# Tile 0's attention units beside the last gate chunk's products, and its branch, output and query steps two units sooner

## The chip, the cores and the metric

One core of a Trainium2 chip runs one launch. The metric is device microseconds of that launch. TensorE (PE) multiplies matrices, VectorE (DVE) reduces and combines, ScalarE (ACT) evaluates functions and copies, GpSimd (POOL) works elementwise and issues gathers, SyncE (SP) issues the transfers. Each engine works through its own queue in order and waits on semaphores for the others.

## The reference, cut to what matters

A decoder layer over 512 tokens and 16 meta tokens, width 1024. The tokens are handled in four tiles of 128 (tile 0 to 3).

```
proj = rms_norm(h) @ w_in           # ak av bk bv ik iw iq | gate logits | aq bq | gate logits
a: 4 heads, each p = softmax(q1 k1) - lam * softmax(q2 k2);  out_a = rms_norm(p @ av) * 0.8
b: index scores pick 128 keys per query; 8 heads of softmax over those keys; out_b = p @ bv
h += (sigmoid(ga) * (out_a @ w_branch_a) + sigmoid(gb) * (out_b @ w_branch_b)) @ w_out
h += peer(rms_norm(h))              # queries, top 16 of product keys, 16384 experts
```

Attention is causal, so tile 0 sees the 16 meta keys and its own 128, tile 1 sees 272 keys, and so on. The choice of keys for b is made in rounds: each round takes the eight largest index scores of every query and removes them, 16 rounds for 128 keys.

## The kernel before, in words

**The projection** (`project`) is one block of all engines. It goes through ten chunks of columns (`CHUNKS`): ak, av, small, iq, gate, gate, aq, bq, gate, gate. Each chunk comes in two halves of the contraction, and each half goes over the tiles; one tile of one half is a slot (`SLOTS`, 86 of them, the last chunk has 78 to 85). A slot is 12 products of 128x512 on TensorE (lines 781 to 783). What other engines do beside it is placed by slot numbers: `EVACUATE` says in which slot ScalarE takes a finished step out of its bank (line 694 for gates), `TURN` when TensorE transposes a rotated step. VectorE's index sums, its rounds for tiles 0 and 1 (`index_best`, lines 509 and 510) and their masks also lie in this block; the last eight rounds of tile 1 follow the last rotation. GpSimd subtracts the high part of each weight piece (line 406).

**Attention and routing** (`mix_and_route`) is the next block; it begins when all engines have ended the first. Its order is one list of 48 units (`ALL_UNITS`): tile by tile, four a-units and eight b-units. A loop over steps runs on every engine, and in step n TensorE makes the scores of unit n (line 1173; b-units in pairs), turns the probabilities of unit n-2 (line 1207) and multiplies those of unit n-3 with the values (line 1229). VectorE takes the maximum of unit n (line 1716) and combines an a-unit (lines 1723 to 1728); ScalarE takes the exponentials (line 1499) and copies turned probabilities (line 1473). The a-units of tiles 1 and 2 also carry index scores for the next tile, and the b-units of tile 1 carry VectorE's 16 rounds for tile 2, spread over the eight heads:

```
ROUNDS_OF_UNIT = (4, 3, 1, 4, 4, 0, 0, 0)
```

**The side work of a tile** hangs on the steps of the next tile. `phase_of(step, t)` is step - 12 (t + 1), and each phase is a constant:

```
TURN_OUTS, BRANCH_B, BRANCH_A, TURN_MIXED, OUT_LEFT, OUT_RIGHT = 3, 4, 5, 6, 7, 8
SQUARES, ROOTS, TURN_HN, QUERY_LEFT, QUERY_RIGHT, TURN_Q = 9, 10, 11, 12, 13, 14
```

`beside(step)` on TensorE turns the outputs (line 1247), multiplies by the branch weights (line 1265), turns the gated sum (line 1271), multiplies by w_out (line 1278), turns the normalized row, multiplies by the query weights and turns the queries. VectorE gates the branches (line 1769), adds the output to the residual stream one step after each half (line 1790), makes the mean of squares at ROOTS (line 1793), and at TURN_HN the inverse root and the normalized row (lines 235 to 238 and 1798), for which TensorE waits. ScalarE squares the stream at SQUARES (line 1518) and takes the root at ROOTS (line 1522); the root of out_a's norm is taken at step 12 t + 10 (line 1507), and VectorE's `sub_squares` and `sub_norm` of out_a lie at steps 12 t + 8 and 12 t + 11. Within a step VectorE's order is: maxima, `beside`, read of a finished output, index sums, combination, rounds.

SP loads the branch, output and query weights in twelve pieces per tile through four slots (`load_piece`): the first four at the block's start, each later one when the product that used its slot is done. The four loads of the first columns of experts wait for the last tile's scores. After the last tile come the experts' columns and their sums, which fill the rest of the time.

Of the kernel before, what the change touches and what calls it, by code (L numbers as in the profile page):

```python
# [28 lines left out]
P = 128  # L29
# [88 lines left out]
assert INDEX_SLOTS[-1] < TURN[IQ_STEPS[-1] + 1]  # L118
ROUNDS = TOPK // 8
ROUNDS_BETWEEN = 2  # L120

# [21 lines left out]
def place_shared(nc, m):  # L143
# [40 lines left out]
    m.bkT = sb("bkT", [P, KEYS])  # L184
    m.ikT = sb("ikT", [P, KEYS])
    at[0] = m.columns_at + 12 * 4 * KEYS
    m.av = sb("av", [P, NT + 1, WIDE])
# [5 lines left out]
    m.free2 = at[0]  # L193
    m.psum = nc.alloc_psum_tensor("psum", [P, 8 * 512], F32)


# [45 lines left out]
def project(nc, m, d):  # L242
# [16 lines left out]
    first_score = [unheld(f"first_score{i}", [P, INDEX_KEYS[i]]) for i in range(INDEXED)]  # L259
    first_maxima = unheld("first_maxima", [P, ROUNDS, 8])  # L260
    index = placer(nc, m.iqT_at)
    m.first_bias = [index(f"first_bias{i}", [P, INDEX_KEYS[i]], BF16) for i in range(INDEXED)]
# [53 lines left out]
    first_added = nc.alloc_semaphore("first_added")  # L316
    first_done = nc.alloc_semaphore("first_done")

    def relus_of(k):
# [38 lines left out]
    with nc.Block() as block:  # L358
# [52 lines left out]
        def _(dve):  # L411
# [99 lines left out]

            def index_mask(i):
# [5 lines left out]
                step(nc.vector.tensor_copy(m.first_bias[i][:], out[:]))  # L518

            def index_sums():  # L520
# [20 lines left out]
                index_best(0, (len(INDEX_GROUPS) - 1) * ROUNDS_BETWEEN, ROUNDS)  # L541
                index_mask(0)
                index_best(1, 0, ROUNDS // 2)

            roots = 0
            dve.wait_ge(values_zeroed, 1)
            for q, n in enumerate(ROT_STEPS):
# [52 lines left out]
                rotate_in_bank(oh, xh, cg[0:r, i], sg[0:r, i], HEAD // 2, q).then_inc(rotated, 1)  # L600
            index_best(1, ROUNDS // 2, ROUNDS)
            index_mask(1)

        @block.scalar
        def _(act):
# [59 lines left out]
            def evacuate(n):  # L665
# [26 lines left out]
                else:  # L692
                    g = CHUNKS[:c].count("gate")
                    nc.scalar.activation(gates_of(m, i, 4 * g, 4), ps.rearrange("p (c w) -> p c w", c=4), ACT.Sigmoid,
                                         scale=inv_x[0:r, i:i + 1]).then_inc(evacuated, 1)

            for slot in range(LAST_SLOT):
                if slot == LAM_SLOT:
                    act.wait_ge(lam_dots, 1)
                    nc.scalar.activation(lam2[:], lam2[:], ACT.Exp).then_inc(lam_exps, 1)  # L700
                if slot < len(SLOTS):
                    c, _, piece, i = SLOTS[slot]
                    n = c * PIECES + piece
                    if i == 0 and 1 <= n < N_PIECES - 1:
                        split_weights(n + 1)
                for n in range(len(STEPS)):
                    if EVACUATE[n] == slot:
                        evacuate(n)
                for q in range(len(TURN)):
                    if TURN[q] + 1 == slot:  # L710
                        turn_out(q)
                for k, (tile, lo, hi, per_bank) in enumerate(INDEX_GROUPS):
                    if INDEX_SLOTS[k] + 1 == slot:
                        act.wait_ge(first_scored, k + 1)
                        if k >= 4:
                            act.wait_ge(first_added, k - 1)
                        nc.scalar.activation(relus_of(k).rearrange("p (b h) k -> p b (h k)", b=2), index_scores(k), ACT.Relu
                                             ).then_inc(first_used, 1)

        @block.tensor  # L720
        def _(pe):
# [14 lines left out]
            def turn(q):  # L736
# [12 lines left out]
                last.then_inc(turned, 1)  # L749

            turn_x(0)
            turn_x(1)
            for slot in range(LAST_SLOT):
                if 1 <= slot < NT - 1:
                    turn_x(slot + 2)
                if slot < len(SLOTS):
# [7 lines left out]
                    if part == 0 and n >= 6:  # L764
                        if STEPS[n - 6][1] in IN_BANK:
                            pe.wait_ge(rotated, ROT_STEPS.index(n - 6) + 1)
                        else:
                            pe.wait_ge(evacuated, TAKEN_BY_ACT[n - 6])
                    w = width_of(piece)
# [40 lines left out]
def keys_of(i):  # L810
    return META + (i + 1) * P
# [143 lines left out]
def mix_and_route(nc, m, d):  # L955
# [96 lines left out]
             "extra_ready extra_spread_out extra_known extra_used extra_act extra_summed extra_added").split()  # L1052
    s = {n: nc.alloc_semaphore("m_" + n) for n in names}
    w_loaded = [nc.alloc_semaphore(f"piece_loaded{k}") for k in range(W_SLOTS)]
# [8 lines left out]
    turned_weights = bank(m, 3)[:, 0:GATE_PARTS * P].rearrange("p (t a) -> p t a", a=GATE_PARTS)  # L1063

    def unit(i, kind, h):
        return i * UNITS + (h if kind == "a" else A_HEADS + h)
# [6 lines left out]
    def phase_of(step, t):  # L1073
        return step - UNITS * (t + 1)

# [10 lines left out]
    with nc.Block() as block:  # L1086
# [65 lines left out]
        def _(pe):  # L1152
# [84 lines left out]
            def turn_outs(t):  # L1237

                if t >= 1:
                    pe.wait_ge(s["qT_ready"], t)  # L1240
                for k, src in enumerate((out_b, out_a)):
                    if k == 0:
# [3 lines left out]
                    for c in range(4):  # L1246
                        last = nc.tensor.transpose(bank(m, SIDE + k)[:, c * P:(c + 1) * P],
                                                   src[:, t % 2, c * P:(c + 1) * P], m.ident[:])
                    last.then_inc(s["outs_turned"], 1)
# [156 lines left out]

            for step in range(LAST_STEP + 1):
                if step < len(ALL_UNITS):
# [3 lines left out]
                    elif h % 2 == 0:  # L1412
                        scores_in_halves([(i, kind, h, 0), (i, kind, h + 1, 0)])
                if 2 <= step < len(ALL_UNITS) + 2:
                    turn(*ALL_UNITS[step - 2])
                if 3 <= step < len(ALL_UNITS) + 3:
                    value(*ALL_UNITS[step - 3])
# [39 lines left out]
        def _(act):  # L1457
# [115 lines left out]

            for step in range(LAST_STEP + 2):
                early = (NT - 1) * UNITS + 2 <= step < len(ALL_UNITS) + 2
                if 2 <= step < len(ALL_UNITS) + 2:
                    turn_out(*ALL_UNITS[step - 2])
# [102 lines left out]
        def _(dve):  # L1680
            link = chain(dve, s["dve_order"])

            def rounds(i, first, n):
# [47 lines left out]
            def read_a(i):  # L1731

                dve.wait_ge(s["valued"], unit(i, "a", A_HEADS - 1) + 1)
                if i >= 2:
                    dve.wait_ge(s["outs_turned"], 2 * (i - 1))
                nc.vector.tensor_tensor(out_a[:, i % 2].rearrange("p (h w) -> p h w", h=A_HEADS),
                                        bank(m, VALUE_BANK).rearrange("p (h w) -> p h w", h=A_HEADS),
                                        bcast(recip[:, 0:A_HEADS], 2, P), ALU.mult).then_inc(s["a_read"], 1)

            def read_b(i):  # L1740
                dve.wait_ge(s["scores_used"], SCORE[(i, "b", B_HEADS - 1, 0)] + 1)
                link(nc.vector.reciprocal(recip[:, A_HEADS:], total[:, 2 * A_HEADS:]))
                dve.wait_ge(s["valued"], unit(i, "b", B_HEADS - 1) + 1)
                nc.vector.tensor_tensor(out_b[:, i % 2].rearrange("p (h w) -> p h w", h=B_HEADS),
                                        bank(m, VALUE_BANK).rearrange("p (h w) -> p h w", h=B_HEADS),
                                        bcast(recip[:, A_HEADS:], 2, HEAD), ALU.mult).then_inc(s["b_read"], 1)

            def sub_squares(t):

                a = out_a[:, t % 2]  # L1750
                dve.wait_ge(s["a_read"], t + 1)
# [4 lines left out]
            def sub_norm(t):  # L1756

                dve.wait_ge(s["sub_root_ready"], t + 1)
                inverse_root(nc, link, sub_inv[:], sub_root[:], sub_ms[:])
                a3 = out_a[:, t % 2].rearrange("p (h w) -> p h w", h=A_HEADS)  # L1760
                link(nc.vector.tensor_tensor(a3, a3, bcast(sub_inv[:], 2, P), ALU.mult))
# [256 lines left out]

            for i in range(INDEXED):
                nc.vector.tensor_copy(bias[:, i, 0:keys_of(i)], m.first_bias[i][:]).then_inc(s["bias_ready"], 1)  # L2020
            extra_dotted = 0
            for step in range(LAST_STEP + 2):
                i, kind, h = ALL_UNITS[step] if step < len(ALL_UNITS) else (NT, "a", step - len(ALL_UNITS))
# [11 lines left out]
                if i == NT:  # L2035
                    chosen_beside(step)
                if kind == "a" and h == 2 and i >= 1:
                    read_b(i - 1)
# [401 lines left out]
```

## Time and profile before

| what | value |
|---|---|
| median of 3 runs | 1714.75 us (1709.83 to 1715.69) |
| the profiled execution's own time | 1711.36 us |
| its span | 1709.6 us, 27691 instructions |
| busy share PE / DVE / ACT / POOL | 96% / 80% / 40% / 43% |
| projection, up to its last product | about 266 us |
| tile 0's units | about 267 to 284.5 us |
| tile 1's units | about 284.5 to 349 us |

The span is what the profile covers; the own time is that execution's device time. Matmul ends are modelled, so a busy PE is not a PE at its peak; PE time is read from one start to the next. The clock is TensorE's granted clock as a share of 2.4 GHz, so 0.50 is its 1.2 GHz level.

### The profile page before, as it was taken

How to read it: one execution, taken by the hardware profiler on the slowest of the kernel's cores; microseconds unless marked ns; L12 is line 12 of the kernel's file. 1: busy time of each engine (PE TensorE's matmuls, PEld its weight loads, DVE VectorE, ACT ScalarE, POOL GpSimd, SP SyncE). 2: the span in 40 equal slices, each digit the busy share in tenths (PEclk: the TensorE clock that was granted, in tenths of full speed). 3: DMA queues.
4: the chain of work that ended last, by engine and by line, in shares of the span. 5: the costliest groups of instructions: out<-in, count | busy, mean ns of one | idle time of the engine just before them, and what ended most of it. 6: DMA issues, size and time to landing. Idle time of an engine off the chain costs nothing.

```text
span 1709.6 us, 27691 instructions
## 1 busy us (share of the span) xinstructions
PE 1638.1 (96%) x10085; PEld 1453.4 (85%) x10089; DVE 1360.0 (80%) x3104; ACT 684.3 (40%) x1020; POOL 737.0 (43%) x539
## 2 busy tenths in 40 slices
PE   7999998989889999999999999999999999999998
PEld 6777886565656678989999999988999999999998
DVE  5684964758678879999999941995799988889886
ACT  4333335141323333336545643653343333333332
POOL 4243430000000578968777876778454222222220
PEclk9999998999999999999999999999999999999999
DMA  4132313535343899979998999999999999999993
GB/s 169 45 99 75 99 50 124 170 126 172 127 166 129 311 404 327 366 257 329 333 359 274 325 374 358 334 323 380 361 396 369 343 351 340 358 344 351 355 349 128
DMA packets 163401, 455.07 MB, mean 266 GB/s; under 512 B 16336, under 2 KB 50768, under 8 KB 159968
## 3 DMA queue, kind: packets, MB, share of 16 engines
q1 hardware_dynamic: 117040, 285.85, 47.1%
q0 software_dynamic: 46080, 167.79, 26.9%
q8 instruction: 61, 1.00, 0.2%
q14 instruction: 44, 0.36, 0.1%
q10 hardware_dynamic: 176, 0.07, 0.0%
HBM read 413.80 MB, written 39.85 MB: 265 GB/s over the span
## 4 chain that ended last, share of the span: by engine, by line
PE 61%; DVE 11%; DMA 5%; ACT 3%; POOL 2%; issue 2%; SPq 0%; DVEq 0%; ACTq 0%
PE psum L2244 27%; PE psum L1278 7%; PE psum L1354 6%; PE psum L1355 5%; PE psum L1356 5%; PE psum L1265 3%; DMA u<-in_u 3%; PE psum L1383 2%; PE psum L1173 2%; DVE hot L2014 2%; DVE psum L1892 2%; DVE rows_sb L1843 1%; POOL ul L1639 1%; DVE hot L2011 1%; DMA w<-act_mat 1%
## 5 line engine op out<-in xcount | busy, mean ns | idle before, releaser
L1639 POOL TENSOR_TENSOR ul<-u,uh 128x1024 fp32r<-128x1024 f32 x128 | 309.0, 2418 | 355.7 <-ACT uh L1546 354.1
L1354 PE MATMUL psum<-split,uh 128*128 128x352 f32 x1024 | 344.7, 337 | 11.2 <-POOL ul L1639 9.5
L1355 PE MATMUL psum<-split,uh 128*128 128x352 f32 x1024 | 332.2, 324 | 0.0
L1356 PE MATMUL psum<-split,ul 128*128 128x352 f32 x1024 | 331.5, 324 | 0.0
L2244 PE MATMUL psum<-wh,vl 128*128 128x352 f32 x1024 | 328.1, 320 | 0.0
L2217 POOL DMA_INDIRECT v_row<-in_v,tri x128 | 143.6, 1122 | 320.1 <-DVE mixed L2316 311.2
L1354 PEld LDWEIGHTS psum<-split,uh 128*128 128x128 f32 x1024 | 193.9, 189 | 18.3 <-POOL ul L1639 14.7
L1546 ACT CAST uh<-u 128x1024 fp32r<-128x1024 f32 x128 | 133.9, 1047 | 187.3 <-DMA u<-in_u 187.2
L1355 PEld LDWEIGHTS psum<-split,uh 128*128 128x128 f32 x1024 | 194.2, 190 | 1.4 <-issue 1.4
L1356 PEld LDWEIGHTS psum<-split,ul 128*128 128x128 f32 x1024 | 194.0, 190 | 0.0
L2244 PEld LDWEIGHTS psum<-wh,vl 128*128 128x128 f32 x1024 | 192.1, 188 | 0.0
L2244 PE MATMUL psum<-wh,vh_first 128*128 128x352 f32 x512 | 166.0, 324 | 1.9 <-DVE wl L2302 1.3
L2244 PE MATMUL psum<-wh,vh_second 128*128 128x352 f32 x512 | 165.9, 324 | 0.0
L2244 PE MATMUL psum<-wl,vh_first 128*128 128x352 f32 x512 | 165.1, 322 | 0.0
L2244 PE MATMUL psum<-wl,vh_second 128*128 128x352 f32 x512 | 164.7, 322 | 0.0
L2316 DVE SCALAR_TENSOR_TENSOR mixed<-v_row,w,mixed 128x1024 f32<-128x1024 f32 x127 | 162.3, 1278 | 0.5 <-DVE mixed L2316 0.5
L406 POOL TENSOR_TENSOR wlo<-wraw,whi 128x512 fp32r<-128x512 f32 (+1 forms) x80 | 98.2, 1260 | 149.4 <-ACT whi L614 149.4
L781 PE MATMUL psum<-whi,xTh 128*128 128x512 f32 (+1 forms) x344 | 134.9, 392 | 6.7 <-DVE rot L482 4.8
L783 PE MATMUL psum<-whi,xTl 128*128 128x512 f32 (+1 forms) x344 | 131.8, 383 | 0.0
L782 PE MATMUL psum<-wlo,xTh 128*128 128x512 f32 (+1 forms) x344 | 131.6, 383 | 0.0
L1843 DVE SCALAR_TENSOR_TENSOR rows_sb<-rows_sb,psum 128x1024 f32<-128x1024 f32 x86 | 104.5, 1217 | 27.7 <-DMA rows_sb<-in_u_rows,tri 27.6
L2277 ACT CAST vh_second<-v 128x1024 fp32r<-128x1024 f32 x64 | 67.3, 1052 | 128.7 <-PE psum L2244 88.3
(348 smaller groups left out, 3239.1 us busy)
## 6 DMA issues: line engine op xcount, KB each, us to landing
u<-in_u SPq DMA_DIRECT2D x128, 512.0 KB, 7.2
v<-in_v SPq DMA_DIRECT2D x64, 1024.0 KB, 5.4
act_mat<-act_w SPq DMA_DIRECT2D x128, 176.0 KB, 7.1
w<-act_mat SPq DMA_DIRECT2D x64, 352.0 KB, 9.6
wraw<-in_w_wide SPq DMA_DIRECT2D x18, 1024.0 KB, 5.1
w_low<-in_w_branch_b SPq DMA_DIRECT2D x8, 1024.0 KB, 5.3
w_high<-in_w_branch_a SPq DMA_DIRECT2D x8, 1024.0 KB, 5.4
w_low<-in_w_out SPq DMA_DIRECT2D x8, 1024.0 KB, 5.3
```

Source lines behind the costliest of these rows:

```text
L781: nc.tensor.matmul(ps, xh, wh, start=(part == 0 and k == 0), stop=False)
L782: nc.tensor.matmul(ps, xh, wl, start=False, stop=False)
L783: last = nc.tensor.matmul(ps, xl, wh, start=False, stop=(part == PIECES - 1 and k == PK - 1))
L1354: nc.tensor.matmul(out, high[:, c], dense_x[0][:, c], start=(c == 0), stop=False)
L1355: nc.tensor.matmul(out, high[:, c], dense_x[1][:, c], start=False, stop=False)
L1356: last = nc.tensor.matmul(out, low[:, c], dense_x[0][:, c], start=False, stop=(c == DC - 1))
L1546: nc.scalar.copy(uh[:, n % UH_COLS], u[:, n % U_COLS]).then_inc(s["u_high"], 1)
L1639: nc.gpsimd.tensor_tensor(ul[:, n % U_COLS], u[:, n % U_COLS], uh[:, n % UH_COLS].bitcast(F32), ALU.subtract).then_inc(s["u_low"], 1)
L1843: nc.vector.scalar_tensor_tensor(ring[k % U_RING], ring[k % U_RING], 1.0, hn0, ALU.mult, ALU.mult, accum_out=dots[:, k:k + 1]).then_inc(s[ ...
L2217: nc.gpsimd.indirect_dma_start(out=rows_sb[k % V_RING][:], out_offset=None, in_=d.v.rearrange("i j n -> (i j) n"), in_offset=bass.Indirect ...
L2244: mm = nc.tensor.matmul(bank(m, c)[:, 0:WIDTH], lhs, rhs, start=first and k == 0 and p == 0, stop=final and p == 2)
L2316: nc.vector.scalar_tensor_tensor(mixed0[:], rows_sb[n % V_RING][:], m.w0[:, n:n + 1], mixed0[:], ALU.mult, ALU.add).then_inc(s["mixed"], 1)
```

## The change

Tile 0's twelve units leave the loop of the second block, which now begins at step 12. They are put into the last gate chunk of the projection, two units to a slot: one in the middle of a slot's products and one behind them (`beside_products`). VectorE, ScalarE and TensorE have their own small versions of scores, maximum, exponentials, combination, turn, copy and value for them. Their scores go to banks 2, 3, 7 and 0 and then to 2 and 3 in turn; turns use bank 4 and values bank 1. Tile 1's last eight rounds are spread one to a unit over units 4 to 11; out_a's squares, root and norm and both output reads of tile 0 lie in the chunk, and the outputs are kept in `first_out`. ScalarE's evacuations of the last chunk come one slot later. In the second block `phase_of` is larger by two for tile 0, so its side work stands at steps 13 to 24. Nothing else of the second block's order is changed; `ROUNDS_OF_UNIT` is as it was.

```diff
-    EVACUATE.append(max([_at] + EVACUATE[-1:]))
+    EVACUATE.append(max([_at + (_c == len(CHUNKS) - 1)] + EVACUATE[-1:]))
...
+FIRST_SQUARES_AT, FIRST_ROOT_AT, FIRST_NORM_AT = 11, 12, 14
+FIRST_ROUNDS_AT = (4, 5, 6, 7, 8, 9, 10, 11)
+FIRST_SCORE_BANKS = [2, 3, 7, 0] + [2, 3] * (FIRST_SCORES // 2 - 2)
...
-            index_best(1, ROUNDS // 2, ROUNDS)
-            index_mask(1)
...
+            def combine_first(h):
+                dve.wait_ge(m.sem["scores_used"], 2 * h + 2)
...
+                nc.vector.scalar_tensor_tensor(probs[:, at], probs[:, at + 1], ratio[:, h:h + 1], probs[:, at],
+                                               ALU.mult, ALU.add).then_inc(m.sem["combined"], 1)
...
+            for x in range(FIRST_UNITS + 4):
+                if x < FIRST_UNITS:
+                    for n in scores_of_first(x):
+                        max_of_first(n)
...
+                if x < A_HEADS:
+                    combine_first(x)
+                if x in FIRST_ROUNDS_AT:
+                    r = ROUNDS // 2 + FIRST_ROUNDS_AT.index(x)
+                    index_best(1, r, r + 1)
...
+            def score_first(u):
...
+                    if group == 2:
+                        pe.wait_ge(m.sem["scores_used"], k + 1)
+                    elif group >= 3:
+                        pe.wait_ge(m.sem["scores_used"], 2 * (group - 1) + k + 1)
...
+            def beside_products(x):
+                if 2 <= x < FIRST_UNITS + 2:
+                    turn_first(x - 2)
+                if 3 <= x < FIRST_UNITS + 3:
+                    value_first(x - 3)
+                if x < A_HEADS or x < FIRST_UNITS and (x - A_HEADS) % 2 == 0:
+                    score_first(x)
...
+                        if k == PK // 2 - 1 and slot >= FIRST_SLOT:
+                            beside_products(2 * (slot - FIRST_SLOT))
                     last.then_inc(multiplied, 1)
+                    if slot >= FIRST_SLOT:
+                        beside_products(2 * (slot - FIRST_SLOT) + 1)
...
+FIRST_SOONER = 2
...
-        return step - UNITS * (t + 1)
+        return step - UNITS * (t + 1) + (FIRST_SOONER if t == 0 else 0)
...
-            for step in range(LAST_STEP + 1):
+            for step in range(UNITS, LAST_STEP + 1):
...
-                    if step == UNITS * t + ROOTS:
+                    if t >= 1 and step == UNITS * t + ROOTS:
```

## Rows read from the trace of the kernel before

**Rows 1.** Busy times by stretch (length, PE, PEld, DVE, ACT, POOL; clock; DMA share, GB/s).
```profile
243.45:265.84 22.39, 22.39 (x97) 17.82 (x95) 2.07 (x7) 4.56 (x5) 5.04 (x4) 1.00 0.00 0
267.00:284.50 17.50, 15.30 (x105) 11.59 (x105) 9.63 (x38) 10.95 (x41) 0.00 (x0) 0.80 0.81 301
284.50:300.09 15.59, 13.21 (x109) 11.44 (x109) 12.13 (x34) 11.54 (x34) 0.00 (x0) 0.89 0.01 2
340.99:348.67 7.68, 6.64 (x70) 6.03 (x68) 4.18 (x15) 6.76 (x15) 0.00 (x0) 1.00 0.57 197
348.67:377.58 28.91, 25.19 (x135) 15.84 (x134) 14.89 (x32) 9.15 (x23) 0.00 (x0) 1.00 0.41 146
```

**Rows 2.** TensorE's timeline in the projection (start, us): index scores between products.
```profile
152.21 0.39 PE L783 MATMUL psum<-whi,xTl 128*128 128x512 f32 x1
...
152.53 0.52 PE L797 MATMUL psum<-ikT,iqT 64*128 64x144 f32 x4
...
153.32 0.40 PE L782 MATMUL psum<-wlo,xTh 128*128 128x512 f32 x1
```

**Rows 3.** TensorE's timeline: a pair of b scores, its masks, a turn, a value.
```profile
282.24 0.52 PE L1173 MATMUL psum<-bkT,abqT 64*128 64x144 f32 x4
...
282.69 0.30 PE L1182 MATMUL psum<-bias,ident_b 128*128 128x144 bf16 x2
...
282.83 0.38 PE L1207 MATMUL psum<-ident,probs 128*128 128x128 f32 x2
...
283.05 0.56 PE L1229 MATMUL psum<-bv,pT 128*128 128x64 f32 x4
```

**Rows 4.** VectorE's timeline in tile 0's a-units: two maxima in a row.
```profile
269.91 0.52 DVE L1716 TENSOR_REDUCE nmax<-psum 128x1 f32<-128x144 f32 x2
...
271.97 0.52 DVE L1716 TENSOR_REDUCE nmax<-psum 128x1 f32<-128x144 f32 x2
```

**Rows 5.** Timeline of ScalarE and TensorE at tile 1's start.
```profile
284.01 1.28 ACT L1507 ACT_TABLE_LOAD   x1
...
285.79 1.28 ACT L1499 ACT_TABLE_LOAD   x1
...
293.08 0.96 PE L1173 MATMUL psum<-akT,abqT 64*128 64x256 f32 x8
...
296.21 0.83 PE L1173 MATMUL psum<-akT,abqT 64*128 64x256 f32 x8 [0.34 <-ACT probs L1499]
```

**Rows 6.** Timeline of GpSimd and VectorE, 222 to 228 us.
```profile
222.66 5.04 POOL L406 TENSOR_TENSOR wlo<-wraw,whi 128x512 fp32r<-128x512 f32 x4 [7.15 <-ACT whi L614]
...
226.76 0.97 DVE L236 TENSOR_TENSOR root<-inv 128x8 f32<-128x8 f32 x1
```

**Rows 7.** Timeline of TensorE and VectorE, 334 to 348 us.
```profile
334.06 7.09 PE L1278 MATMUL psum<-w_high,mixedT 128*128 128x512 f32 x16
...
334.23 0.69 DVE L1752 TENSOR_TENSOR sub_sq<-out_a 128x512 f32<-128x512 f32 x1
...
335.75 0.57 DVE L1687 MAX8 maxima<-score 128x8 f32<-128x400 f32 x1
...
340.87 0.44 DVE L1716 TENSOR_REDUCE nmax<-psum 128x1 f32<-128x272 f32 x1
...
343.11 0.44 DVE L1716 TENSOR_REDUCE nmax<-psum 128x1 f32<-128x272 f32 x1 [1.21 <-PE psum L1182]
...
346.06 0.16 DVE L235 RECIPROCAL inv_r<-root_r 128x1 f32<-128x1 f32 x1 [2.02 <-ACT root_r L1522]
...
347.65 1.09 PE L1271 MATMUL psum<-ident,row 128*128 128x128 f32 x8 [1.00 <-DVE row L1798]
```

**Rows 8.** Busy times by stretch, tile 3's turned row (columns as in rows 1).
```profile
534.00:536.00 2.00, 0.44 (x5) 0.30 (x5) 1.71 (x4) 2.00 (x5) 0.00 (x0) 0.98 0.00 0
536.00:538.00 2.00, 2.00 (x15) 2.00 (x16) 0.00 (x0) 0.57 (x2) 0.00 (x0) 0.50 0.00 0
```

**Rows 9.** TensorE's timeline: the transposes in the second of these.
```profile
536.98 1.92 PE L1271 MATMUL psum<-ident,row 128*128 128x128 f32 x8
```

More of the change, by code:

```diff
@@ L119 @@
 ROUNDS = TOPK // 8
+FIRST_SLOT = SLOTS.index((len(CHUNKS) - 1, CHUNKS[-1], 0, 0))
+FIRST_UNITS = A_HEADS + B_HEADS
+FIRST_KEYS = META + P
+FIRST_TURN_BANK, FIRST_VALUE_BANK = 4, 1
+FIRST_SCORES = 2 * A_HEADS + B_HEADS
+FIRST_SQUARES_AT, FIRST_ROOT_AT, FIRST_NORM_AT = 11, 12, 14
+FIRST_ROUNDS_AT = (4, 5, 6, 7, 8, 9, 10, 11)
+assert len(FIRST_ROUNDS_AT) == ROUNDS // 2 and FIRST_UNITS + 3 <= 2 * (len(SLOTS) - FIRST_SLOT)
+FIRST_SCORE_BANKS = [2, 3, 7, 0] + [2, 3] * (FIRST_SCORES // 2 - 2)
+SCORES_AT_7_AND_0 = 2
+FIRST_TURN_BANK_OF, FIRST_VALUE_BANK_OF = ([n for n in range(len(STEPS)) if STEP_BANKS[n % 6] == b][-1]
+                                           for b in (FIRST_TURN_BANK, FIRST_VALUE_BANK))
 ROUNDS_BETWEEN = 2
@@ L317, in project, with scores_of_first, first_score_bank, probs_of_first @@
     first_done = nc.alloc_semaphore("first_done")
+    def scores_of_first(u):
+        return [2 * u, 2 * u + 1] if u < A_HEADS else [A_HEADS + u]
+    def first_score_bank(n):
+        return bank(m, FIRST_SCORE_BANKS[n])[:, 0:FIRST_KEYS]
+    def probs_of_first(u):
+        return 2 * (u % 2) if u < A_HEADS else (u - A_HEADS) % 4
+    def halves_of(slot):
+        return range(2 * (slot - FIRST_SLOT), 2 * (slot - FIRST_SLOT) + 2) if slot >= FIRST_SLOT else ()
     def relus_of(k):
@@ L517, in index_mask @@
                 step(nc.vector.tensor_tensor(own, own, m.tri_b[:], ALU.add))
-                step(nc.vector.tensor_copy(m.first_bias[i][:], out[:]))
+                last = nc.vector.tensor_copy(m.first_bias[i][:], out[:])
+                if announced is None:
+                    step(last)
+                else:
+                    last.then_inc(announced, 1)
             def index_sums():
@@ L695, in evacuate, with copy_first, exp_first @@
                                          scale=inv_x[0:r, i:i + 1]).then_inc(evacuated, 1)
+            def copy_first(u):
+                act.wait_ge(m.sem["p_turned"], u + 1)
+                if u >= 2:
+                    act.wait_ge(m.sem["valued"], u - 1)
+                nc.scalar.copy(pT[:, u % 2], bank(m, FIRST_TURN_BANK)[:, 0:2 * P]).then_inc(m.sem["pT_ready"], 1)
+            def exp_first(n, u):
+                act.wait_ge(m.sem["max_ready"], n + 1)
+                before = max([w for w in range(u) if probs_of_first(w) // 2 == probs_of_first(u) // 2
+                              and (w < A_HEADS or u < A_HEADS or probs_of_first(w) == probs_of_first(u))], default=-1)
+                if before >= 0:
+                    act.wait_ge(m.sem["p_turned"], before + 1)
+                at = probs_of_first(u) + (n % 2 if u < A_HEADS else 0)
+                nc.scalar.activation(probs[:, at], first_score_bank(n), ACT.Exp, bias=nmax[:, n:n + 1],
+                                     accum_out=total[:, n:n + 1]).then_inc(m.sem["scores_used"], 1)
             for slot in range(LAST_SLOT):
@@ L706, in _ @@
                 for n in range(len(STEPS)):
-                    if EVACUATE[n] == slot:
+                    if EVACUATE[n] == slot and STEPS[n][0] < len(CHUNKS) - 1:
                         evacuate(n)
@@ L711, in _ @@
                         turn_out(q)
+                for x in halves_of(slot):
+                    if 2 <= x < FIRST_UNITS + 2:
+                        copy_first(x - 2)
+                    if x < FIRST_UNITS:
+                        for n in scores_of_first(x):
+                            exp_first(n, x)
+                    if x == FIRST_ROOT_AT:
+                        act.wait_ge(m.sem["sub_ms_ready"], 1)
+                        nc.scalar.activation(root[:, 0:A_HEADS], ms[:, 0:A_HEADS], ACT.Sqrt).then_inc(m.sem["sub_root_ready"], 1)
+                for n in range(len(STEPS)):
+                    if EVACUATE[n] == slot and STEPS[n][0] == len(CHUNKS) - 1:
+                        evacuate(n)
                 for k, (tile, lo, hi, per_bank) in enumerate(INDEX_GROUPS):
@@ new lines, in turn_first @@
+            def turn_first(u):
+                if u == 0:
+                    pe.wait_ge(evacuated, TAKEN_BY_ACT[FIRST_TURN_BANK_OF])
+                if u < A_HEADS:
+                    pe.wait_ge(m.sem["combined"], u + 1)
+                else:
+                    pe.wait_ge(m.sem["scores_used"], A_HEADS + u + 1)
+                if u >= 1:
+                    pe.wait_ge(m.sem["pT_ready"], u)
+                for key, _, col in blocks_of(0):
+                    last = nc.tensor.transpose(bank(m, FIRST_TURN_BANK)[:, col:col + P], probs[:, probs_of_first(u), key:key + P],
+                                               m.ident[:])
+                last.then_inc(m.sem["p_turned"], 1)
@@ new lines, in value_first @@
+            def value_first(u):
+                pe.wait_ge(m.sem["pT_ready"], u + 1)
+                if u == 0:
+                    pe.wait_ge(evacuated, TAKEN_BY_ACT[FIRST_VALUE_BANK_OF])
+                if u == A_HEADS:
+                    pe.wait_ge(m.sem["a_read"], 1)
+                for k, (_, t, col) in enumerate(blocks_of(0)):
+                    if u < A_HEADS:
+                        dst, v = bank(m, FIRST_VALUE_BANK)[:, u * P:(u + 1) * P], m.av[:, t, u * P:(u + 1) * P]
+                    else:
+                        h = u - A_HEADS
+                        dst, v = bank(m, FIRST_VALUE_BANK)[:, h * HEAD:(h + 1) * HEAD], m.bv[:, t]
+                    last = nc.tensor.matmul(dst, pT[:, u % 2, col:col + P], v, start=(k == 0), stop=(k == 1),
+                                            skip_group_check=True)
+                last.then_inc(m.sem["valued"], 1)
@@ L768, in _ @@
                             pe.wait_ge(evacuated, TAKEN_BY_ACT[n - 6])
+                    if part == 0 and c == len(CHUNKS) - 1 and STEP_BANKS[n % 6] in (7, 0):
+                        pe.wait_ge(m.sem["scores_used"], 2 * SCORES_AT_7_AND_0)
                     w = width_of(piece)
@@ L1240, in turn_outs @@
                     pe.wait_ge(s["qT_ready"], t)
-                for k, src in enumerate((out_b, out_a)):
+                for k in range(2):
                     if k == 0:
@@ L1572, in gates @@
                                    bank(m, 6 + b).rearrange("p (t j) -> p t j", t=HOT)).then_inc(s["gate_out"], 1)
[L1574 removed]
+            for step in range(UNITS, LAST_STEP + 2):
                 early = (NT - 1) * UNITS + 2 <= step < len(ALL_UNITS) + 2
[L1576 removed]
+                if UNITS + 2 <= step < len(ALL_UNITS) + 2:
                     turn_out(*ALL_UNITS[step - 2])
@@ L2036, in _ @@
                     chosen_beside(step)
-                if kind == "a" and h == 2 and i >= 1:
+                if kind == "a" and h == 2 and i >= 2:
                     read_b(i - 1)
```

97 lines of the change are left out of this document (84 added, 13 removed).

## The prediction

> **What bounds the kernel now.** I read the page first, then the stretches around the change, then TensorE's, VectorE's and ScalarE's timelines in them. The stretches [rows 1] are the frame. While the last gate chunk is projected, TensorE runs products without a gap (22.39 us busy in 22.39) and VectorE and ScalarE are nearly free (2.07 and 4.56 us). Tile 0's attention follows, 17.5 us at a mean clock of 0.80, a chain between three engines and no product beside it. Then come tile 1's units, to which tile 0's branch, output and query products are hung. In the order of time a step there is as long as TensorE's work in it, unless TensorE waits for a row that VectorE makes. All later starts hang on earlier work of this kernel, so I let any shift here reach the end in full.
>
> I number the units as the code does: tile 1 has steps 12 to 23 (12 to 15 are its "a" heads, 16 to 23 its "b" heads), tile 2 starts at 24. Tile 0's side work stood at steps 15 to 26 and goes to 13 to 24. I follow five places.
>
> **1. The units inside the chunk.** Removed: tile 0's own stage, 17.5 us [rows 1]. Added to TensorE between products: eight groups of scores with their masks, and twelve times two transposes and four value passes. Two score heads of the same width, put between products earlier in the projection, moved the stream by 153.32 - 152.21 = 1.11 us for two product intervals of 22.39/97 = 0.23 and the group, so 0.65 for a group with both switches [rows 2]; its two mask products took 282.83 - 282.69 = 0.14 [rows 3]. A group is 0.79; packed, from its first score to the transposes, it was 0.59. Two transposes are 283.05 - 282.83 = 0.22 and four value passes between 0.44 (at the transposes' pace) and 0.56 (their busy time) [rows 3]; I take 0.50. Sum: 8 x 0.79 + 12 x 0.72 = 15.0 us; ends 8 x 0.59 + 12 x 0.66 = 12.6 and, with another 0.1 for each of the sixteen visits, 16.6.
>
> To that come waits of TensorE. The a-units run maximum, exponentials, combination from one to the next in 271.97 - 269.91 = 2.06 us [rows 4]. A half slot, some 1.4 us of products and 1.2 us of units, is longer, so the chain keeps up once it runs. But unit 0 has ScalarE's last weight cast, a gate evacuation and a table load (1.28 us [rows 5]) ahead of its first exponential, and unit 3's scores go to the banks of unit 2 and wait for its exponentials: together I take one chain length, 2.06. And GpSimd subtracts the last weight piece at the same time (5.04 us in the chunk [rows 1]): a 128x8 multiply of VectorE took 0.97 us while GpSimd was in such a run and waits of this kind can hit the small steps of units 0 and 1 [rows 6]; I take one, the 0.97 less the 0.16 of a small step without it [rows 7], 0.8. Ends: 0, and four chain lengths, 8.2. So the chunk grows by 15.0 + 2.9 = 17.9 against the 17.5 removed: **+0.4 us** (-4.9 to +7.3).
>
> On this the Trainium skill ("SBUF — State Buffer", section "Who interferes with whom") says that a VectorE instruction with two inputs in SBUF and a GpSimd instruction that reads SBUF exclude each other for a whole instruction. By it the combining step of units 0 and 1, which reads two rows of probabilities, would wait as well as the small multiply, and the term would be 1.6 in place of 0.8; the 0.97 us agrees with it [rows 6].
>
> Of the cover that goes with tile 0's stage: the first four weight pieces land in it (301 GB/s over 17.5 us, 5.3 MB [rows 1]). They are issued at the new block's start; the two of branch b, 2 MB, need some 7 us at that rate, and the first product now comes after two steps, turned outputs and a copy, about 9 us. Still hidden, price 0, up to +2 if not. SP's order and its loads per step are otherwise the same, two steps earlier.
>
> **2. The start of tile 1.** Before, ScalarE loads the square root's table for tile 0 and the exponential's again, 1.28 us each, just as tile 1 begins [rows 5]. The four a-steps take 15.59 us [rows 1], 3.9 each, where one that nothing disturbs took 296.21 - 293.08 = 3.13 [rows 5]. The root now lies in the chunk and steps 12 and 13 have no turns of tile 0 behind them: 4 x 3.13 = 12.5, so **-3.1 us** (-5 to 0). That branch b and a now follow scores in steps 14 and 15 adds their own 7 us each as it did in 16 and 17.
>
> **3. The normalized row of tile 0.** This is where I expect the loss. Tile 0's squares, roots and turned row stood at steps 21, 22, 23: light steps, 7.68 us together [rows 1], in which VectorE has only maxima, the root and the row. They move to 19, 20, 21. VectorE's search rounds for tile 2 do not move: they hang on tile 1's b heads, (4, 3, 1, 4, 4, 0, 0, 0), that is four rounds at step 19 and four at step 20. There they lay beside the output products, 14 us of cover. Now step 18 holds the last output product, and in VectorE's queue come: the second half of the residual, four rounds, a maximum and the mean of squares, tile 1's squares, four rounds, a maximum, then the inverse root and the row for which TensorE waits. Four rounds are 340.87 - 335.75 = 5.12 us and tile 1's squares 335.75 - 334.23 = 1.52 [rows 7]: 2 x 5.12 + 1.52 = 11.8 us put between residual and row. VectorE's waits on that way before, 1.21 and 2.02 us [rows 7], are filled by it: 11.8 - 3.2 = **+8.5 us**. TensorE, which before waited 1.00 us for the row [rows 7], waits nine to ten, and behind its waiting transposes stand the scores of step 22, so ScalarE and VectorE get nothing new either. Ends: +7 (if some maxima vanish too) and +11.8 (nothing absorbed).
>
> **4. The other moved steps.** The branch steps and the mixed row change only which heads they stand with. Steps 24 to 26 hold two query products and the turned query now, 28.91 us [rows 1], of which two products of 7.1 [rows 7] leave 14.7, 4.9 for an a-step; after, these steps keep their 4.9 and lose the products, which steps 22 and 23 carry with short waits of their own: **+0.9 us** (-1 to +2).
>
> **5. The clock.** After a stretch with TensorE busy for 0.44 of 2 us, the clock in the next two was 0.50, its 1.2 GHz level [rows 8], and the eight transposes that fell there took 1.92 us [rows 9] against 1.09 [rows 7]. A wait of nine us will leave it there too; the eight transposes and the scores, turns and values of step 22, about 2 us at full speed, take twice as long: **+2.0 us** (0 to +9, if the query products are caught too).
>
> **Sum.** 0.4 - 3.1 + 8.5 + 0.9 + 2.0 = +8.7 us. The profiled execution took 1711.36 us with its span of 1709.6; this gives 1720.1 for it. It lies 3.4 under the median of the three runs, whose mean is 1713.4; on that mean I get 1722.
>
> **The rivals.** Forecast: slower through place 3, 1722, own range 1717 to 1728. Chance 0.48.
>
> Rival A, not slower: the rounds do not hold the row back. Mechanism: TensorE reaches the turned row late anyway, or VectorE reaches its rounds before the last output product ends. Places 3 and 5 go, sum -1.8: 1711.6. For it: VectorE is idle before and after the rounds, 14.89 of 28.91 us busy in the next steps [rows 1]. Against it: the rounds of step 19 stand behind the residual's second half, which needs the last output product, and a queue doesn't pass. It decides at a round total under about 3 us; I count 10.2. Chance 0.20, for what I misread of the order.
>
> Rival B, the units cost the chunk more: each of the a-units and some b-units leave TensorE waiting. +5 us at place 1: 1727. For it: the a-chain of 2.06 us is two thirds waits between engines [rows 4]. Against: twelve b-steps of slack behind it. Chance 0.13.
>
> Rival C, the clock stays low into the query product: the 16 passes of one product, 7.1 us [rows 7], take twice that, +7: 1729. For it: over most of the transposes the clock was still 0.50 [rows 8, 9]. Against: step 22 has scores and values between. Chance 0.10. The Trainium skill ("TensorE: Matmul & The Clock Gate", "Part 4: PE-mode transpose") says that transposes do not raise the clock; by it this rival is likelier than 0.10, and the 0.50 beside the transposes agrees [rows 8, 9].
>
> Rival D, the units slide in almost free: place 1 at its lower end, -4.9, all else as forecast: 1717. Chance 0.09.
>
> **How the numbers follow.** A measurement here tells about 0.3%, 5.1 us, from no change: same is 1709.6 to 1719.9. Faster: the lower part of A, 0.07. Same: most of A (0.13), most of D (0.08) and the low end of the forecast (0.08), 0.29. Slower: the rest, 0.64. The range leaves out the tails of A and of C: 1711 to 1731.
>
> **What would show it.** In the changed kernel: the last chunk's stretch near 40 us with TensorE waits of 2 to 4 us, and tile 1's first score within 3 us of where it was (place 1); the second score group of tile 1 some 3 us after the first (2); eight rounds of VectorE between the residual's second half and the row, and a TensorE wait of nine us on the row (3); a clock of 0.50 just behind it (5). Wrong I am if that wait is under 3 us, or if tile 1 begins more than 5 us sooner.

## The result, and the profile after

The changed kernel takes 1726.35 us in the median (1722.75 to 1734.84, 7 runs), the kernel before 1714.75 us (1708.53 to 1718.6, 7 runs). The medians differ by 11.6 us; the ratio, estimated from all the runs and not the quotient of the medians, is 1.008, 95% interval 1.006 to 1.0101: slower, by 0.8%. The profiled execution of the changed kernel has a span of 1721.0 us, 11.4 above the span before, at a mean clock of 0.988 (before 0.989).

Busy times by stretch in the changed kernel: the last gate chunk with tile 0's units; from the end of the output product to step 22; steps 22 and 23; steps 24 to 27. The columns are those of [rows 1].

```profile
243.45:280.56 37.11, 36.59 (x218) 28.65 (x216) 20.69 (x71) 19.46 (x53) 5.05 (x4) 1.00 0.00 1
330.70:347.53 16.83, 7.53 (x71) 6.75 (x69) 13.91 (x36) 6.77 (x14) 0.00 (x0) 0.82 0.27 93
347.53:368.05 20.52, 20.52 (x61) 11.04 (x61) 5.79 (x11) 5.26 (x10) 0.00 (x0) 0.81 0.39 130
368.05:392.51 24.46, 19.12 (x146) 17.09 (x145) 14.55 (x35) 12.46 (x30) 0.00 (x0) 0.86 0.18 63
```

The chunk grew from 22.39 us to 37.11, with one gap of 0.52 us in TensorE's work. The light stretch up to the end of the turned row, 7.68 us before, is 16.83 us long, and TensorE is idle in more than half of it. Below, TensorE in the same stretches (start, us; waits in brackets with what ended them):

```profile
245.13 0.52 PE L896 MATMUL psum<-akT,abqT 64*128 64x144 f32 x4
...
249.95 0.41 PE L920 MATMUL psum<-ident,first_probs 128*128 128x128 f32 x2 [0.52 <-DVE first_probs L659]
...
281.89 0.83 PE L1383 MATMUL psum<-akT,abqT 64*128 64x256 f32 x8 [1.33 <-PEq L398]
...
345.63 1.97 PE L1481 MATMUL psum<-ident,row 128*128 128x128 f32 x8 [9.26 <-DVE row L2007]
347.53 1.47 PE L1383 MATMUL psum<-bkT,abqT 64*128 64x256 f32 x8
...
351.17 9.09 PE L1488 MATMUL psum<-w_low,headT 128*128 128x512 f32 x16
...
378.93 1.60 PE L1383 MATMUL psum<-akT,abqT 64*128 64x256 f32 x8 [0.76 <-ACT relu_ring L1698]
...
396.07 1.12 PE L1475 MATMUL psum<-w_low,headT 128*128 128x512 f32 x2 [0.84 <-ACT headT L1724]
```

Tile 1 begins at 281.89 us, 2.6 sooner than its 284.50 before. The row that TensorE waited 1.00 us for [rows 7] is now waited for 9.26 us, and what follows, transposes, scores and the first query product, runs at a low clock. VectorE in the stretch says why:

```profile
330.90 0.69 DVE L1999 TENSOR_TENSOR stream<-stream,psum 128x512 f32<-128x512 f32 x1 [4.55 <-PE psum L1488]
331.51 0.57 DVE L1896 MAX8 maxima<-score 128x8 f32<-128x400 f32 x1
...
336.64 0.44 DVE L1925 TENSOR_REDUCE nmax<-psum 128x1 f32<-128x272 f32 x1
...
337.06 0.68 DVE L1961 TENSOR_TENSOR sub_sq<-out_a 128x512 f32<-128x512 f32 x1
...
338.57 0.57 DVE L1896 MAX8 maxima<-score 128x8 f32<-128x400 f32 x1
...
343.69 0.44 DVE L1925 TENSOR_REDUCE nmax<-psum 128x1 f32<-128x272 f32 x1
...
344.05 0.15 DVE L253 RECIPROCAL inv_r<-root_r 128x1 f32<-128x1 f32 x1
...
344.82 0.75 DVE L2007 TENSOR_SCALAR row<-stream,inv_r 128x1024 f32<-128x1024 f32 x1
```

Between the residual's second half and the row lie four search rounds, tile 1's squares, and four rounds more: 344.05 - 331.51 = 12.5 us with no wait in them. The rounds and squares alone are 336.64 - 331.51, 338.57 - 337.06 and 343.69 - 338.57, together 11.8 us, as predicted.

To follow the shift past this place I use one mark, the start of tile 1's first branch product, the next side product after tile 0's. It stands at 396.07 us above; in the kernel before, where the second line is the mark and the first tile 0's own branch product:

```profile
303.11 7.13 PE L1265 MATMUL psum<-w_low,headT 128*128 128x512 f32 x16 [0.85 <-ACT headT L1514]
...
386.90 1.55 PE L1265 MATMUL psum<-w_low,headT 128*128 128x512 f32 x3 [0.84 <-ACT headT L1514]
```

The mark is 396.07 - 386.90 = 9.2 us later. From the mark to the end of the span it is 1322.7 us before and 1324.9 after.

### The profile page after: what moved, and what is told of

It is laid out like the page before. It is cut to its first block, busy times and chain, and to the rows that moved or that the text cites. A ratio compares the mean times of both kernels' runs of the same rounds, so it can differ in the third digit from the quotient of the medians.

```text
span 1721.0 us, 27699 instructions
## 1 busy us (share of the span) xinstructions
PE 1638.3 (95%) x10085; PEld 1453.3 (84%) x10089; DVE 1362.7 (79%) x3103; ACT 688.3 (40%) x1023; POOL 766.3 (45%) x539
## 4 chain that ended last, share of the span: by engine, by line
PE 49%; DVE 23%; DMA 6%; ACT 2%; issue 2%; POOL 2%; SPq 0%; DVEq 0%; ACTq 0%
PE psum L2452 27%; PE psum L1488 5%; DVE hot L2223 3%; DVE rows_sb L2052 3%; PE psum L1475 3%; PE psum L1564 3%; PE psum L1565 2%; PE psum L1566 2%; DVE psum L2101 2%; DVE hot L2220 2%; DMA u<-in_u 2%; PE psum L1383 2%; DVE abqT L2052 1%; POOL ul L1849 1%; DMA w<-act_mat 1%
## 5 line engine op out<-in xcount | busy, mean ns | idle before, releaser
L2425 POOL DMA_INDIRECT v_row<-in_v,tri x128 | 172.2, 1345 | 291.2 <-DVE mixed L2524 279.6
```

Source lines behind the costliest of these rows:

```text
L2425: nc.gpsimd.indirect_dma_start(out=rows_sb[k % V_RING][:], out_offset=None, in_=d.v.rearrange("i j n -> (i j) n"), in_offset=bass.Indirect ...
```

## The experiments

All were timed against the kernel before. "Mark" is its start in each kernel's one profile less 386.90 us; "rest" is from the mark to the end of the span.

| kernel | median, us | ratio, 95% | mark | rest, us |
|---|---|---|---|---|
| changed | 1726.35 | 1.008 (1.006 to 1.0101) | +9.2 | 1324.9 |
| units alone | 1711.98 | 0.9985 (0.9962 to 1.0007) | -6.4 | 1330.0 |
| units alone, again | 1709.22 | 0.9963 (0.9949 to 0.9977) | -3.4 | 1324.2 |
| rounds behind the row | 1714.13 | 1.0 (0.9986 to 1.0014) | +3.7 | 1328.7 |
| rounds under products | 1712.42 | 0.9994 (0.9974 to 1.0013) | -3.5 | 1326.4 |
| one sooner | 1718.29 | 1.0017 (1.0 to 1.0034) | +4.1 | 1329.4 |
| before, rounds later | 1725.01 | 1.0052 (1.0032 to 1.0072) | +8.5 | 1329.8 |
| wait kept busy | 1720.95 | 1.0042 (1.0028 to 1.0057) | +7.3 | 1321.2 |
| query as before | 1716.84 | 1.0011 (0.9991 to 1.0031) | +2.2 | 1324.9 |

The rest varies by 9 us from profile to profile (before lies near its lower end), so a single span says less than its mark and the medians do. The mark has a scatter of its own: in tile 1's first a-steps TensorE's clock fell to 0.50 in four of these profiles (units alone again, rounds behind the row, one sooner, wait kept busy) and not in the others with the units in the chunk, which is worth some 3 us.

**Units alone.**

```diff
-FIRST_SOONER = 2
+FIRST_SOONER = 0
```

> The changed kernel with FIRST_SOONER = 0: tile 0's units stay inside the gate chunk, its branch, output and query steps go back to the steps of before. Theory (the loss is made by the moved steps, above all by eight search rounds of tile 2 that stand uncovered ahead of tile 0's normalized row): tile 1's first score stays 2.6 us earlier than before, the wait of TensorE for the row falls from 9.26 us to about 0, and the whole is 1712 us, 2 to 3 under the kernel before and 14 under the changed one. Rival 1 (the units in the chunk cost the time, through colliding engines or the order of the queues): it stays at 1720 to 1727. Rival 2 (about 5 of the 11.6 us are made after 700 us, in the stage of gathers, whatever goes before): 1716 to 1719.

Its TensorE timeline: tile 1's start, its first b unit, tile 0's branch product, and the row.

```profile
281.39 0.83 PE L1383 MATMUL psum<-akT,abqT 64*128 64x256 f32 x8 [1.33 <-PEq L398]
...
293.66 0.83 PE L1383 MATMUL psum<-bkT,abqT 64*128 64x256 f32 x8
...
296.68 1.55 PE L1475 MATMUL psum<-w_low,headT 128*128 128x512 f32 x3 [0.85 <-ACT headT L1724]
...
341.22 1.09 PE L1481 MATMUL psum<-ident,row 128*128 128x128 f32 x8 [1.00 <-DVE row L2007]
```

Tile 0's branch product starts 303.11 - 296.68 = 6.4 us sooner and the gain holds to the mark; the row is waited for 1.00 us, as before. Rival 1 falls: the units in the chunk are a gain. The total, 3 under before, was met, though its interval still holds no change; rival 2, that a part is lost in the late stage anyway, put it at 1716 to 1719, above this median; but the profile does lose 7 us behind the mark. So it ran again:

> The kernel with tile 0's units inside the gate chunk and all its later steps where they were, once more, to narrow its interval against the kernel before. Theory: 0.9985 again, 1711 to 1713 us. Rival (no difference): 1714 to 1716.

0.9963, with its interval below 1, and only 1.5 us lost in the rest: no fixed loss there. The median, 1709.22, is lower than the 1711 to 1713 expected. Its mark is 3 us worse than in the first run, because TensorE fell to its lower clock in tile 1's first a-steps, where no product lies beside the units. Its scores of steps 14 and 15:

```profile
287.60 1.47 PE L1383 MATMUL psum<-akT,abqT 64*128 64x256 f32 x8 [0.77 <-ACT probs L1709]
...
291.64 1.47 PE L1383 MATMUL psum<-akT,abqT 64*128 64x256 f32 x8
```

At full clock such a group takes 0.83 us. Two executions of one program differ in this.

**Before, rounds later.** The suspected cost without the change:

```diff
-ROUNDS_OF_UNIT = (4, 3, 1, 4, 4, 0, 0, 0)
+ROUNDS_OF_UNIT = {2: (4, 3, 1, 0, 0, 4, 4, 0), 3: (4, 3, 1, 4, 4, 0, 0, 0)}
```

> The kernel before, tile 0's units where they were, with the last eight search rounds of tile 2 moved from steps 19 and 20 to steps 21 and 22, between its output product and the normalized row of tile 0 at step 23. It brings the suspected cost without the change. Theory: TensorE waits 8 to 10 us for the row there, where it waited about a microsecond, the clock falls, and the whole is 1722 to 1726 us, 8 to 11 over the kernel before. Rival (rounds ahead of the row are hidden by tile 1's own units there): 1714 to 1717.

```profile
354.08 1.97 PE L1271 MATMUL psum<-ident,row 128*128 128x128 f32 x8 [7.74 <-DVE row L1798]
355.98 1.71 PE L1173 MATMUL psum<-akT,abqT 64*128 64x256 f32 x8
```

TensorE's wait for the row is back, 7.74 us against 9.26 in the changed kernel and a little under the 8 to 10 expected, and so is the low clock behind it: 1.71 us for a score group that takes 0.95. The median is 10 us over the kernel before, as the theory had it. Nothing else of the change is in this kernel.

**Rounds behind the row.** The same table line in the changed kernel, where steps 21 and 22 come after the row is made.

> The changed kernel with the last eight search rounds of tile 2 at tile 1's sixth and seventh unit of b (steps 21 and 22), behind the normalized row, under the query product, and not at steps 19 and 20. Theory: the wait for the row falls from 9.26 us to 1 to 3 (what is left is the residual add, the squares and the row itself), tile 0's turned row starts 7 to 9 us sooner, and the whole is 1716 to 1719 us, 7 to 10 under the changed kernel. If tile 2's mask is then late for step 24's unit, 2 to 4 of that are given back. Rival (the place of the rounds decides nothing; the missing products beside the last units do, since each unit has its own pace): the row's wait shrinks but the steps behind it grow by as much, 1724 to 1727.

```profile
340.62 1.09 PE L1481 MATMUL psum<-ident,row 128*128 128x128 f32 x8 [1.00 <-DVE row L2007]
...
347.23 9.85 PE L1488 MATMUL psum<-w_low,headT 128*128 128x512 f32 x16 [3.48 <-DVE headT L2011]
```

The wait for the row is gone, 12 us come back in the median, 1714.13 where 1716 to 1719 was expected, and 5.4 at the mark. The mark would be some 3 us better without the low clock in this profile's first a-steps: its first branch product starts at 294.09 us, the changed kernel's at 290.85. But the rounds of step 21 now stand ahead of the evacuation of the turned row (headT): a new wait of 3.48 us, and again a slow product behind it. So the next run:

**Rounds under products.**

```diff
-ROUNDS_OF_UNIT = (4, 3, 1, 4, 4, 0, 0, 0)
+ROUNDS_OF_UNIT = {2: (0, 4, 4, 0, 0, 0, 4, 4), 3: (4, 3, 1, 4, 4, 0, 0, 0)}
```

> The changed kernel with tile 2's sixteen search rounds only at tile 1's units beside which a product of tile 0 runs: four each at steps 17 and 18 (output) and at 22 and 23 (query), none at 16 and none at 19 to 21. Theory: as in the run with the rounds behind the row, TensorE waits about 1 us for the row; the 3.48 us that it waited there for headT (VectorE was in the rounds of step 21) fall to 0.5 to 1.5, and step 16 is 1 to 2 us shorter; the whole is 1709 to 1712 us, 3 to 5 under that run's 1714. Rival (the rounds at step 23 make tile 2's mask late and the units of steps 24 and 25 wait for it): nothing gained, 1713 to 1717.

```profile
337.01 1.09 PE L1481 MATMUL psum<-ident,row 128*128 128x128 f32 x8 [1.00 <-DVE row L2007]
...
340.75 7.13 PE L1488 MATMUL psum<-w_low,headT 128*128 128x512 f32 x16 [0.60 <-DVE headT L2011]
...
372.12 1.70 PE L1383 MATMUL psum<-akT,abqT 64*128 64x256 f32 x8 [0.76 <-ACT relu_ring L1698]
```

Both waits are short, the product is back at 7.13 us, and the mark is 12.7 us sooner than in the changed kernel. The median, 1712.42, is a little above what was expected and cannot be told from before, nor clearly from the run with the rounds behind the row. Against the first run of the units alone, whose first a-steps also ran at full clock, the mark is 2.9 us later. That sits in steps 24 to 27, now without products: 24.2 us for 20.5, with a low clock in part of them (1.70 us for a score group that takes 0.95).

**One sooner.** FIRST_SOONER = 1.

> The changed kernel with FIRST_SOONER = 1: tile 0's branch, output and query steps one unit sooner. Four of the eight rounds (step 19) are then under the second output product, four (step 20) are not. Theory, a dose: the wait for the row is 9.3 less about 5.9, some 3 to 4 us, and the whole is 1717 to 1721 us. Rival (the rounds are not it, the mere lack of products beside tile 2's first units is): one unit without a product more, 1714 to 1716. Rival (units in the chunk): 1724 to 1727, as with two.

```profile
348.41 1.97 PE L1481 MATMUL psum<-ident,row 128*128 128x128 f32 x8 [6.27 <-DVE row L2007]
...
346.82 0.16 DVE L253 RECIPROCAL inv_r<-root_r 128x1 f32<-128x1 f32 x1 [1.75 <-ACT root_r L1732]
```

The total lies in the expected range, and its ratio between those of none and two sooner. The wait, 6.27 us, is longer than the 3 to 4 expected. Four rounds fewer stand ahead of the row, but ScalarE's root was under the second four in the changed kernel (VectorE took it there without a wait); here it comes after the only four, and VectorE waits 1.75 us for it, the second line, which is VectorE's.

**Query as before.** Branch and output steps two units sooner, squares, row and query where they were:

```diff
-        return step - UNITS * (t + 1) + (FIRST_SOONER if t == 0 else 0)
+        j = step - UNITS * (t + 1)
+        if t > 0 or j >= ROOTS:
+            return j
+        return j + FIRST_SOONER if j + FIRST_SOONER <= SQUARES else -1
```

> The changed kernel with tile 0's branch and output steps two units sooner and its squares, row and query steps at the units of before (steps 21 to 25). The rounds stay at steps 16 to 20. Theory (the eight rounds at 19 and 20 cost because no product of TensorE lies beside them, not because the row as such comes late): the row is waited for less than 2 us, but steps 19 and 20 still last some 5 us each in place of the 2.3 of a bare unit; the query products are again beside tile 2's units of a. Whole: 1714 to 1719 us. Rival (only the row behind the rounds mattered): as with the units alone, 1711 to 1713. Rival (the early branch products, in tile 1's units of a, cost as much again): 1722 to 1727.

```profile
337.62 0.87 PE L1420 MATMUL psum<-ident,probs 128*128 128x128 f32 x3 [2.07 <-ACT pT L1686]
...
344.62 0.87 PE L1420 MATMUL psum<-ident,probs 128*128 128x128 f32 x3 [4.95 <-ACT pT L1686]
...
349.02 1.91 PE L1484 MATMUL psum<-ident,row 128*128 128x128 f32 x8
```

No wait stands ahead of the row any more, but the turns of the units of steps 20 and 21 wait 2.07 and 4.95 us. ScalarE's copy is named there. ScalarE works in order, and the exponential ahead of the second copy (343.53 us) had waited 6.05 us for a maximum that stands behind the rounds in VectorE's queue. So the rounds cost here too, though not through the row. By the median it is the theory's 1714 to 1719. Its interval, 0.9991 to 1.0031, holds no change, but lies clear of that of the units alone in the same set (0.9949 to 0.9977), so the rival of the row alone falls. The early branch and output steps do not explain this loss by themselves: the rounds under products have them as well, and lose no more than 3 us at the mark.

**Wait kept busy.** The price of the clock by itself, on the changed kernel. Ahead of the row TensorE already runs 24 matmuls of an identity whose result nobody uses (idle matmuls); here it runs 160 of them in its wait:

```diff
-BUSY_BEFORE_MIXED, BUSY_BEFORE_HN = 18, (24, 10, 10)
+BUSY_BEFORE_MIXED, BUSY_BEFORE_HN = 18, (160, 10, 10)
```

> The changed kernel with 160 in place of 24 idle matmuls ahead of tile 0's normalized row, so that TensorE is busy through its wait; the row comes no sooner. It prices the clock by itself. Theory (the wait's own length is most of the loss, the half clock behind it a smaller part): the turned row starts at the same time as in the changed kernel (345 to 346 us), then 0.9 on the turned row, 0.7 on the scores and about 2 us on the left query product are saved: 1722 to 1724 us, 2 to 4 under the changed kernel. Rival (the clock is most of it): 1716 to 1719. Rival (the clock costs nothing that the next wait would not give back): 1725 to 1728.

TensorE's timeline, and the clock around it, first of this kernel and then of the changed one:

```profile
337.69 9.10 PE L1464 MATMUL psum<-ident_b 128*128 128x128 bf16 x160
348.45 1.09 PE L1481 MATMUL psum<-ident,row 128*128 128x128 f32 x8 [1.67 <-DVE row L2007]
...
352.20 7.13 PE L1488 MATMUL psum<-w_low,headT 128*128 128x512 f32 x16 [0.60 <-DVE headT L2011]
...
346.00:350.00 4.00, 2.33 (x27) 1.97 (x25) 2.22 (x7) 0.58 (x2) 0.00 (x0) 1.00 0.00 0
350.00:354.00 4.00, 3.40 (x21) 2.26 (x18) 3.36 (x4) 2.45 (x5) 0.00 (x0) 1.00 0.01 2
```

```profile
342.00:346.00 4.00, 0.37 (x2) 0.37 (x3) 3.33 (x10) 0.58 (x2) 0.00 (x0) 0.50 0.00 0
346.00:350.00 4.00, 4.00 (x22) 3.38 (x21) 0.63 (x2) 0.00 (x0) 0.00 (x0) 0.50 0.00 0
350.00:354.00 4.00, 4.00 (x11) 2.45 (x11) 3.79 (x9) 2.45 (x5) 0.00 (x0) 0.50 0.00 2
354.00:358.00 4.00, 4.00 (x10) 1.71 (x9) 1.37 (x2) 0.00 (x0) 0.00 (x0) 0.85 0.00 0
```

The row comes no sooner behind the last output product: 14.9 us after its end in both kernels. The clock never falls there. From the turned row to the first score of step 24 it takes 367.13 - 348.45 = 18.7 us in place of 368.05 - 345.63 = 22.4, so the low clock behind the wait costs 3.7 us, within the theory's 2 to 4. To the mark 4.7 us are saved, the last 1.0 of them in steps 24 to 27, where the order is the same and the clock differs from profile to profile. By the medians it is 5.4 us and by the ratios 0.4%, more than the theory, but the two kernels were timed in different sets and both intervals are several us wide. The rival of 7 to 10 us is not met. (The row starts 2.8 us later here than in the changed kernel because the clock was 0.50 in tile 1's first a-steps, from 286 to 290 us, long before the idle matmuls.)

## Why the prediction came out as it did

The forecast was 1722 us, slower through place 3; 1726.35 is slower through place 3, inside its own range. By place, at the mark:

| place | predicted | measured | from |
|---|---|---|---|
| 1 units in the chunk | +0.4 | -2.6 | tile 1's start, 284.50 to 281.89 |
| 2 start of tile 1 | -3.1 | -3.3 | units alone: 293.66 - 281.39 = 12.27 for 15.59 |
| 3 row behind the rounds | +8.5 | +8.3 | 16.83 - 7.68, less 0.9 of slow transposes |
| 4 other moved steps | +0.9 | +4.0 | steps 24 to 27, 24.46 for 20.5 without products |
| 5 clock | +2.0 | +3.7 | wait kept busy, row to step 24 |
| not placed | 0 | -0.9 | what is left of 9.2 |
| sum | +8.7 | +9.2 | the mark |

Place 3 held in mechanism and size: the rounds fill VectorE's queue where the prediction put them, the wait is 9.26 us, and the test without the change waits 7.74 us and loses 10 by the medians. The near agreement of the sum is luck: it hides misses of 3.0, 3.1 and 1.7 us that cancel. Place 1 failed in its waits: of the 2.9 us only one wait of 0.52 came. The table load and evacuation ahead of unit 0's first exponential passed, but for those 0.52, under products of the next half slots, since its turn comes two halves behind its scores; what was added, 37.11 - 22.39 = 14.7 us, less that wait, is 14.2 against 15.0. The 0.8 us for GpSimd was too much as well: under GpSimd's run of four (5.05 us from 245.87) unit 0's combining step took 0.67 us where the next ones took 0.37, so 0.30; TensorE's wait of 0.52 ended with this step. VectorE's small steps just ahead of it were no longer than in the next unit (0.16, 0.14 and 0.27 us). GpSimd's and VectorE's rows there:

```profile
245.87 5.05 POOL L446 TENSOR_TENSOR wlo<-wraw,whi 128x512 fp32r<-128x512 f32 x4 [5.76 <-ACT whi L708]
...
249.13 0.67 DVE L659 SCALAR_TENSOR_TENSOR first_probs<-first_probs,first_ratio 128x144 f32<-128x144 f32 x1
...
251.49 0.37 DVE L659 SCALAR_TENSOR_TENSOR first_probs<-first_probs,first_ratio 128x144 f32<-128x144 f32 x1
```

The exclusion that the Trainium skill states ("SBUF — State Buffer", "Who interferes with whom") may be what lengthened this step with two SBUF inputs; it cost a fraction of the 0.8 or 1.6 us that I derived. The weight pieces, which lost their cover, cost nothing that shows: before branch b's first product TensorE waits 1.12 us for ScalarE's copy.

Place 2 came out near its size, but the run does not say by which cause. Before, the clock in these four steps was 0.89 [rows 1], in the units alone it was 1.00, and in their second run, where it fell, the four took 14.52 us, only 1.1 fewer than before. The table load and the missing turns are not told from the clock.

Place 5 was sized by the transposes and step 22 alone, 2.0 us, and these cost 0.9 each. But the clock stayed at 0.50 into the left query product, 9.09 us against 7.13, which adds 2.0. That is rival C's mechanism at 2.0 of its 7 us. The Trainium skill's sentence that transposes do not raise the clock ("TensorE: Matmul & The Clock Gate", "Part 4: PE-mode transpose") agrees with the trace as far as it goes, 0.50 through all eight; but the scores and values behind them and about a quarter of a dense product's work ran at 0.50 as well.

Place 4 was 3.1 us too small. It let steps 24 to 26 keep 4.9 us each without their products. Below, the first scores of steps 24 and 28 in the kernel before, and then with the rounds behind the row, where no product lies between them and the clock stayed at 1.00:

```profile
348.67 0.95 PE L1173 MATMUL psum<-akT,abqT 64*128 64x256 f32 x8
...
383.34 0.95 PE L1173 MATMUL psum<-bkT,abqT 64*128 64x256 f32 x8
```

```profile
364.88 0.95 PE L1383 MATMUL psum<-akT,abqT 64*128 64x256 f32 x8
...
375.76 0.95 PE L1383 MATMUL psum<-akT,abqT 64*128 64x256 f32 x8 [0.76 <-ACT relu_ring L1698]
...
387.07 0.95 PE L1383 MATMUL psum<-bkT,abqT 64*128 64x256 f32 x8
```

The four steps took 34.67 us before, 20.5 without two products of 7.1; alone they take 22.2, since TensorE waits 0.76 us for the relu ring ahead of steps 26 and 27, which it did not before. In the changed kernel they take 24.46: the other 2.3 us are the low clock in steps 26 and 27, whose scores take 1.60 and 1.51 us. The idle time without products and the clock behind it were both left out of the sum.

Rival A fell with the wait of 9.26, rival B with the cheaper chunk. Rival D, the units almost free, was nearer on place 1 than the forecast, and fell with the total, 1717. Rival B's ground was misread: of the a-chain's 2.06 us VectorE waits for ScalarE in 0.69, a third and not two thirds. The 2.2 us lost behind the mark lie within the 9 us by which that part varies; why it varies was not tested.

The best version is the units alone: 1711.98 and 1709.22 us in two sets of twelve runs, under both kernels, in the second set clearly under the one before. From the rounds under products, 1712.42, it is not told apart for certain, as the intervals overlap.

## What to carry to other kernels

When a step is moved earlier on the engine that bounds, list what stays where it was on the other engines' queues between that step's inputs and its output; here eight untouched search rounds came between. Work that was free beside a long product costs its full time where no product lies beside it, so move both or neither, and try the parts of a change alone: the half priced at +0.4 us was the gain here, and the half that was to start work sooner was the loss.

## What the runs showed of the hardware

In TensorE's wait of 9.26 us the granted clock fell from 1.00 to 0.50, and it stood at 0.50 until 354 us, though TensorE was busy without a gap from 346 on; 160 idle matmuls in the wait kept it at 1.00. So this wait cost 3.7 us more behind it. How far the low clock reaches differs: behind the wait of 6.27 us in the run one sooner the transposes took 1.97 us too, but the left query product, 3.5 us after their start, took 7.09 us and not 9.09.

A dozen attention units with their chains between three engines, put between products in half slots of 1.4 us, made TensorE wait once, for 0.52 us, and added 14.7 us to the chunk where the same units took 17.5 us by themselves.
